# A hybrid decoder step with fp32 weights used as they land, in two column halves, with transfers of at most 1 MB

## The edit

The float32r parts and the passes that make them are gone. TensorE multiplies fp32 weights straight from the ring, which now has 20 slots. A unit is 128 rows of 1024 output columns: 40 tokens (stationary) run against columns 0 to 511 into output partitions 0 to 39, and against columns 512 to 1023 into partitions 64 to 103. Two neighbouring units travel in one transfer of 1 MB where both are of the same stream (`QUAD = 2`); in memory such a pair is laid out so that each partition reads 8 KB in one piece. The GLA and FoX weights of attention are applied to token-major x first (`mix_g`, `mix_f`), and the value weights after that, so values of all 264 tokens are never formed. The RMS norm's gain is multiplied into x at the start, its scale is applied to outputs. Gates and the merge are token-major. There are 488 units.

```diff
-RAW, SLOTS = 6, 5
-LEAD = SLOTS - 1
+HALF = 64
+ROWS = HALF + MINE
+WIDE = 512
+BLOCK = 2 * WIDE
...
+RING, QUAD = 20, 2
...
+    units = key(0) + key(1) + own("gq") + key(2) + own("gr", 0, 8) + key(3) + own("gr", 8) + key(4) + own("fq", 0, 8)
+    units += key(5) + own("fq", 8) + key(6) + own("ga0", 0, 8) + key(7) + own("ga0", 8)
+    units += [("gv", i) for i in range(KT)]
+    for n in range(4):
+        units += key(8 + n) + own("ga1", 4 * n, 4 * n + 4)
+    for job in ("pa0", "pa1", "gb0", "fv", "gb1", "pb0", "pb1", "wo0", "wo1"):
+        units += own(job)
     for b in range(FB):
+        units += own(f"gate{b}") + own(f"up{b}")
+        if 0 < b < FB - 1:
+            units += down(b - 1, 0) + down(b - 1, 1)
+    for n in range(NBLOCK):
+        units += down(FB - 2, n) + down(FB - 1, n)
...
+def loads():
+
+    out, u = [], 0
+    while u < UNITS:
+        n = 1
+        if 4 <= u < UNITS - 4:
+            for m in (2, QUAD):
+                same = u + m <= UNITS - 2 and len({of_turn(x) for x in PLAN[u:u + m]}) == 1
+                if u % m == 0 and same:
+                    n = m
+        elif u == UNITS - 4:
+            n = 2
+        out.append((u, n))
+        u += n
+    return out
...
-        raw = sb("weights_raw", [P, RAW, WIDTH])
-        high = sb("weights_high", [P, SLOTS, WIDTH], F32R)
-        low = sb("weights_low", [P, SLOTS, WIDTH], F32R)
+        ring = sb("weights", [P, RING, BLOCK])
...
-                if u >= RAW:
-                    sp.wait_ge(on["low_ready"], u - RAW + 1)
-                sp.dma_start(raw[:, u % RAW, :], source(u)).then_inc(landed[u % RAW], 16)
+                if first + n > RING:
+                    sp.wait_ge(on["units_done"], first + n - RING)
+                slot = first % RING
+                sp.dma_start(ring[:, slot:slot + n, :].rearrange("p n c -> p (n c)"), source(first, n)).then_inc(landed[slot], 16)
...
+            def halves(b, x, w, n, start, stop):
+                for a in range(2):
+                    done = add(psum[HALF * a:HALF * a + MINE, b, 0:n], x, w[:, a * n:a * n + n], start=start, stop=stop)
+                return done
...
+                unit = PLAN[u]
+                slot, value = LANDED[u]
+                pe.wait_ge(landed[slot], value)
+                w = ring[:, u % RING, :]
+                if unit[0] == "key":
...
+                    for m in range(8):
+                        k = 8 * i + m
...
+                        done = add(bank(n % 2, 0, T), w[:, m * P:m * P + P], xg[:, k, :], start=k == 0, stop=k == KT - 1)
+                elif unit[0] == "gv":
...
+                    for j in range(4):
+                        add(psum[strip(j), MIX, 0:DV], mix_g[:, k, strip(j)], w[:, DV * j:DV * j + DV], start=first, stop=last)
+                    for j in range(4):
+                        add(psum[strip(j, NT), MIX, DV:2 * DV], xg[:, k, 0:NT], w[:, DV * j:DV * j + DV], stop=last)
+                    for a in range(2):
+                        done = add(psum[HALF * a:HALF * a + ENDS, RIGHT, 0:P], mix_g[:, k, P:P + ENDS], w[:, P * a:P * a + P], start=first, stop=last)
...
+                else:
+                    b, n, k = unit[1:]
+                    pe.wait_ge(on["turns_read"], TURNS[f"hidden{b}"])
+                    a, m = divmod(k, rows_of(b) // 2)
+                    done = halves(n, hidden[:, b % 2, m, HALF * a:HALF * a + MINE], w, WIDE, b == 0 and k == 0, b == FB - 1 and k == rows_of(b) - 1)
                 done.then_inc(on["units_done"], 1)
...
+                        for n in range(2):
+                            k = 2 * i + n
+                            for s in range(2):
+                                last = add(bank(LEFT + i % 2, (P + ENDS) * n, P + ENDS), x_tok[:, s, P * k:P * k + P], mover_g[:, s, :],
+                                           start=s == 0, stop=s == 1)
```

More of the change, by code:

```diff
@@ L97, in plan @@
 def plan():
[L99 to L111, removed]
@@ L112, in plan, with key, own, down @@
-    for b in range(FB):
[L113 to L116, removed]
+    def key(n):
+        return [("key", n, i) for i in range(2)]
+    def own(job, a=0, z=None):
+        return [("own", job, i) for i in range(a, parts_of(job) if z is None else z)]
+    def down(b, n):
+        return [("down", b, n, i) for i in range(rows_of(b))]
@@ L119 @@
+    for n in range(NBLOCK):
+        units += down(FB - 2, n) + down(FB - 1, n)
+    return units
 PLAN = plan()
 UNITS = len(PLAN)
[L121 to L124, removed]
-AFTER = 8
[L128 to L150, removed]
@@ L176 @@
[L176 to L204, removed]
+AT = {u: n for n, u in enumerate(PLAN)}
@@ new lines, with of_turn @@
+KEYS = GH + FH
+KEY_END = [AT["key", n, 1] for n in range(KEYS)]
+END = {job: AT["own", job, parts_of(job) - 1] for job in JOBS}
+GV_END = AT["gv", KT - 1]
+DOWN_END = [AT["down", FB - 1, n, rows_of(FB - 1) - 1] for n in range(NBLOCK)]
+AFTER = 8
+def of_turn(unit):
+    if unit[0] == "key":
+        return unit[1] < GH
+    return unit[0] == "gv" or (unit[0] == "own" and unit[1] in ("gq", "gr", "pa0", "pa1"))
+def loads():
[12 more added lines that the diff above has]
+    return out
@@ new lines, with places @@
+LOADS = loads()
+def places():
+    landed, at, count, offsets = {}, {}, [0] * RING, [0, 0]
+    for u, n in LOADS:
+        slot, turn = u % RING, of_turn(PLAN[u])
+        assert slot + n <= RING
+        count[slot] += 1
+        for i in range(n):
+            landed[u + i] = (slot, 16 * count[slot])
+        at[u] = offsets[turn]
+        offsets[turn] += n
+    return landed, at, offsets
+LANDED, PLACE, (SHARED_UNITS, TURN_UNITS) = places()
+AT_NARROW, AT_SQUARES, AT_COLUMNS, AT_DECAY, AT_PAST = 1, 2, 4, 6, 13
@@ new lines @@
+AT_TOKENS = [16 + 2 * i for i in range(8)]
+AT_QK = KEY_END[GH - 1] + 5
+AT_MIX_G = [AT_QK + 6 + 4 * i for i in range(8)]
+AT_GLA = GV_END
+AT_LOGITS = [AT_GLA + 11, KEY_END[KEYS - 1] + 4]
+AT_MIX_F = [AT_LOGITS[1] + 8 + 2 * i for i in range(8)]
+AT_FOX = END["fv"]
+AT_NORM = END["wo1"] + 4
+AT_FINAL = END["gate1"]
+assert AT_MIX_G[7] + 2 < AT["gv", 0] and AT_MIX_F[7] + 2 < AT["own", "fv", 0]
+G_ATTN, G_FFN, G_GLA, B_GLA, B_FOX = 0, KT, 2 * KT, 2 * KT + 8, 2 * KT + 8 + GH
+G_ALL = B_FOX + 1
+C_IDENT = 0
@@ new lines @@
+C_PAIR = C_IDENT + P
+C_FF = C_PAIR + ROWS
+C_KEEP = C_FF + FH
+C_KEEP_S = C_KEEP + 2 * OWN
+C_MASK = C_KEEP_S + NT
+C_MASK_S = C_MASK + OWN
+C_PRIOR = C_MASK_S + NT
+C_ALL = C_PRIOR + T
+TURNS = {name: n + 1 for n, name in enumerate(["gq", "gr", "fq", "merged0", "merged1", "resid0", "resid1"] + [f"hidden{b}" for b in range(FB)])}
+READ = {job: J[job] // 2 + 1 for job in JOBS}
+HIDDEN_AT = [END[f"up{b}"] + 2 for b in range(FB)]
+DOWN_DONE = [AT["down", b, 1, rows_of(b) - 1] for b in range(FB)]
@@ L308, in hybrid_step, with table @@
         index = sb("index", [P, PAGES], I32)
[L309 to L315 removed]
+        def table(at, n, rows=P):
+            return tables[0:rows, at:at + n]
+        ident = table(C_IDENT, P)
+        prior = table(C_PRIOR, T)
+        of_rows, of_rows_neg, of_queries, of_samples = (columns[:, n:n + 1] for n in range(4))
+        of_keys = [columns[:, 4 + s:5 + s] for s in range(2)]
         psum = ctx.enter_context(nc.psum_tensor("banks", [P, 8, 512], F32))
[L318 to L319 removed]
+        TURN, MIX, LEFT, RIGHT = 4, 5, 6, 7
         def bank(b, a=0, n=512, rows=P):
@@ L629, in _ @@
-            for u in range(2, LEAD):
-                prepare(u)
-            act.dma_start(rules[:, :], rules_in).then_inc(on["rules_landed"], 16)
+                act.activation(squares[c], x_raw[:, 4 * c:4 * c + 4, :].rearrange("p k t -> p (k t)"), ACT.Square).then_inc(on["x_squared"], 1)
             for u in range(UNITS + AFTER):
-                decays(u)
-                values(u)
+                early(u)
                 gla(u)
-                for g in range(2):
-                    fox(u, g)
+                fox(u)
@@ new lines, in keys, with spread @@
+            def keys(u):
+                for n in range(KEYS):
+                    if u == max(KEY_END[n], AT_SQUARES + 1):
+                        dve.wait_ge(on["units_done"], KEY_END[n] + 1)
+                        out = gla_k[:, n, :] if n < GH else fox_k[:, n - GH, :]
+                        dve.tensor_tensor(out, bank(n % 2, 0, T), rstd_x[:, :], ALU.mult).then_inc(on["keys_ready"], 1)
+            def spread(out, first, by=None):
+                for a in range(2):
+                    last = by(out[:, first + TILES * a:first + TILES * a + TILES, :], a)
+                last.then_inc(on["turns_read"], 1)
@@ new lines, in ending @@
+            def ending(u):
+                for n in range(NBLOCK):
+                    if u == DOWN_END[n]:
+                        dve.wait_ge(on["units_done"], DOWN_END[n] + 1)
+                        dve.tensor_tensor(resid[0:ROWS, n, :], bank(n, 0, WIDE, ROWS), resid[0:ROWS, n, :], ALU.add).then_inc(on["down_added"], 1)
+                        dve.wait_ge(on["down_added"], n + 1)
```

(178 more changed lines are left out.)

1589 lines of the change are left out of this document (693 added, 896 removed).

## The program it belongs to

```python
D_MODEL, SEQ, DEC_BATCH, DEC_SEQ, D_FF = 2048, 256, 8, 8, 5632
z = rmsnorm(x, g_attn) @ w_in            # w_in: 2048 x 10264
gq, gk, gv, gr, ga1, fq, fk, fv, ff, gate_a, gate_b = jnp.split(z, offs, axis=-1)
log_a = log_sigmoid(ga1 @ w_gla_a2 + b_gla_a) / 16      # GLA: 4 heads, 128 x 256 state
lf = log_sigmoid(ff + b_fox_f)                          # FoX: 8 heads of 128
# GLA, chunk-wise, per head
attn = where(causal, q_dec @ k_inv.T, 0); o = q_dec @ S + attn @ v
# FoX: softmax(q k.T / sqrt(128) + c_t - c_s) @ v, samples also over 2 pages of a cache
merged = sigmoid(gate_a) * (o_gla @ w_pa) + sigmoid(gate_b) * (o_fox @ w_pb)
x = x + merged @ w_o
h = rmsnorm(x, g_ffn)
y = rmsnorm(x + (silu(h @ w_gate) * (h @ w_up)) @ w_down, g_final)
```

## The kernel as it stood

| what | value |
|---|---|
| time, median of 3 runs | 902.58 us (885.81 to 928.38) |
| profiled execution: span of the slowest core | 880.2 us (all cores 876.7 to 880.2) |
| fastest timed execution, beside that span | 885.81 us |
| busy, of the span | PE 733.8 us (83%), PEld 475.5 (54%), DVE 692.2 (79%), ACT 591.7 (67%), POOL 21.7 (2%) |
| moved by DMA | 264.92 MB, mean 301 GB/s |
| chain that ended last | PE 37%, DMA 37%, DVE 16%, ACT 7%, issue 2% |
| mean granted TensorE clock | 0.963 to 0.971 on the eight cores |

### Profiler output for the unedited kernel

One profiled execution on the slowest core, in us unless ns is written; L12 is line 12 of the kernel. 1 busy time (PEld: TensorE's weight loads), 2 busy tenths in 40 slices (PEclk: granted clock), 3 DMA queues, 4 the chain that ended last, 5 costly groups with the idle time before them and its releaser, 6 DMA issues.

```text
span 880.2 us, 10446 instructions; the slowest of 8 cores (876.7 to 880.2 us)
## 1 busy us (share of the span) xinstructions
PE 733.8 (83%) x3693; PEld 475.5 (54%) x3693; DVE 692.2 (79%) x794; ACT 591.7 (67%) x743; POOL 21.7 (2%) x33
## 2 busy tenths in 40 slices
PE   6799999999999999987768777777777777777774
PEld 5568888868888888643434333333333333333332
DVE  5657887759686878988888787887877888787886
ACT  6566667646575657777776777776776777677774
POOL 3400000000000000000000000000000000000000
PEclk8879999999999999998988999999999999999998
DMA  8977999979798989999999999999999999999992
GB/s 271 332 247 236 265 289 331 305 215 264 241 293 257 289 254 284 325 335 331 334 327 287 337 332 332 331 335 328 338 326 319 330 330 332 327 335 333 329 338 98
DMA packets 72995, 264.92 MB, mean 301 GB/s; under 512 B 8447, under 2 KB 8703, under 8 KB 72816
## 3 DMA queue, kind: packets, MB, share of 16 engines
q1 hardware_dynamic: 71280, 259.26, 91.6%
q0 software_dynamic: 1232, 3.65, 1.2%
q10 hardware_dynamic: 432, 1.36, 0.5%
HBM read 262.92 MB, written 1.31 MB: 300 GB/s over the span
## 4 chain that ended last, share of the span: by engine, by line
PE 37%; DMA 37%; DVE 16%; ACT 7%; issue 2%; SPq 0%; DVEq 0%; ACTq 0%
PE banks L974 36%; DMA weights_raw<-in_w_gate_up 20%; DVE weights_low L656 13%; DMA weights_raw<-in_w_down 10%; ACT weights_high L449 6%; DMA weights_raw<-in_w_gla 3%; DMA weights_raw<-in_w_out 3%; PE banks L977 1%; DMA weights_raw<-in_w_pb 1%; DVE whole L662 1%; DVE x_own L928 0%; ACT tok L555 0%; SPq L352 0%; SPq L357 0%; DVE area L872 0%
## 5 line engine op out<-in xcount | busy, mean ns | idle before, releaser
L656 DVE TENSOR_TENSOR weights_low<-weights_raw,weights_high 128x1024 fp32r<-128x1024 f32 x490 | 592.4, 1225 | 157.5 <-ACT weights_high L449 142.2
L449 ACT ACTIVATE weights_high<-weights_raw 128x1024 fp32r<-128x1024 f32 x490 | 511.2, 1055 | 195.6 <-DMA weights_raw<-in_w_gate_up 69.7
L974 PE MATMUL banks<-weights_high,parts_x 128*80 128x512 f32 x592 | 257.4, 435 | 115.0 <-DVE weights_low L656 101.1
L974 PE MATMUL banks<-weights_low,parts_x 128*80 128x512 f32 x592 | 239.9, 405 | 0.0
L974 PEld LDWEIGHTS banks<-weights_high,parts_x 128*80 128x80 f32 x592 | 90.2, 152 | 261.4 <-DVE weights_low L656 226.8
L974 PE MATMUL banks<-parts_x,weights_high 128*128 128x264 f32 x928 | 177.3, 290 | 6.6 <-DVE parts_x L952 3.9
L974 PEld LDWEIGHTS banks<-parts_x,weights_high 128*128 128x128 f32 x928 | 150.0, 193 | 15.4 <-issue 5.2
L974 PE MATMUL banks<-parts_x,weights_low 128*128 128x264 f32 x464 | 133.7, 288 | 0.0
L974 PEld LDWEIGHTS banks<-weights_low,parts_x 128*80 128x80 f32 x592 | 91.1, 154 | 28.9 <-issue 4.0
L974 PEld LDWEIGHTS banks<-parts_x,weights_low 128*128 128x128 f32 x464 | 89.2, 192 | 0.0
L974 PE MATMUL banks<-weights_high,parts_own 128*80 128x512 f32 x208 | 84.9, 408 | 0.0
(11 more groups left out here) (214 smaller groups left out, 343.3 us busy)
## 6 DMA issues: line engine op xcount, KB each, us to landing
weights_raw<-in_w_gate_up SPq DMA_DIRECT2D x176, 512.0 KB, 7.1
weights_raw<-in_w_down SPq DMA_DIRECT2D x88, 512.0 KB, 7.0
weights_raw<-in_w_gates SPq DMA_DIRECT2D x64, 512.0 KB, 6.3
weights_raw<-in_w_gla SPq DMA_DIRECT2D x48, 512.0 KB, 6.6
weights_raw<-in_w_fox SPq DMA_DIRECT2D x48, 512.0 KB, 6.4
weights_raw<-in_w_out SPq DMA_DIRECT2D x32, 512.0 KB, 6.6
weights_raw<-in_w_pa SPq DMA_DIRECT2D x16, 512.0 KB, 6.7
weights_raw<-in_w_pb SPq DMA_DIRECT2D x16, 512.0 KB, 6.8
```

Source lines behind the costliest of these rows:

```text
L449: act.activation(high[:, u % SLOTS, :], raw[:, u % RAW, :], ACT.Copy).then_inc(on["high_ready"], 1)
L656: dve.tensor_tensor(low[:, u % SLOTS, :], raw[:, u % RAW, :], high[:, u % SLOTS, :].bitcast(F32), ALU.subtract).then_inc(on["low_ready"], 1)
L974: return pe.matmul(out, lhsT, rhs, start=start, stop=stop, skip_group_check=True)
```

## Timing with the edit

The edit saved 7.7% of the run time.

The changed kernel takes 818.03 us (median of 4 runs, 816.64 to 818.5); the kernel before took 884.14 and 885.81 us. The ratio is 0.9228, 95% interval 0.9207 to 0.925: 7.7% faster. Executions in which some cores ran at a lower granted clock, up to 928.38 us for the kernel before, are left out of all times compared here, and for the one kernel that had no others (the ring of 10 slots, 864.2 to 868.37 us) the spans of its cores at the usual clock are compared with such spans of the other kernels.

A forecast was written before the change was run, and what follows sets the result against it. The prediction took the weight stream as the bound once TensorE leaves the path: 792 us of transfer, 15 us at the end, 8 us for start and early stalls and 3 us from span to time give 818 us, range 780 to 862.

The forecast's parts named there:

- Three float32r products made one fp32 product: TensorE, 100 to 300 us: three products per weight cost too much; one fp32 product with two passes takes TensorE off the path.
- Side-by-side halves: Each unit's two column halves, sent to different output partitions, run concurrently: 0.86 us a unit against 1.58 us of transfer.
- way to a slower kernel: Halves do not overlap: 448 units take 1.72 us each, keys 84 us, about 960 us; slower by over 2% given 0.05.
- The rate of the stream: Weight transfers: about 263 MB at 332 GB/s, 792 us; 1 MB transfers could give 340 GB/s and 785 to 800 us.
- Start and early stalls: Key and value units at the start, mostly covered by 20 slots (some 32 us of transfer); 8 us added with ring stalls.
- The end: After the last weight: stays near 15 us, as about 5 of the last 20 us are transfer.
- span to time: Addition from the kernel's span to its measured time: 3 us.

## Looking back

### Why the prediction was right, and which of its terms were off

The forecast was 818 us (780 to 862) and the time is 818.03 us. The direction and the picture of a kernel that waits for its weights held. The exact agreement is luck: two terms of about 20 us missed in opposite directions, and TensorE was relieved by another part of the change than the one named.

**The main cause.** The new arithmetic takes excess work from TensorE in the first 374 us. Before, TensorE was busy 273.5 of the 274 us from 100 to 374 us while weights arrived at 278 GB/s; after, that stretch ends near 300 us, at 302 GB/s. Against a steady 340 GB/s it cost 50 us before and 22 us after. With the ring and the transfers cut back to about what the old kernel had in flight (10 units, 512 KB each), the median span of a core fell from 879.1 to 837.3 us: 42 us for the arithmetic. The ten further slots gave 16 us (821.5), and the 1 MB transfers 8.5 us (813.0). The room for the ring comes from the same cut, since the slots of the split parts are gone. No run separates, within the 42 us, TensorE's smaller work from the vanished splitting passes. That these were costly where their lead was short is shown on the kernel before: with 3 slots of split parts in place of 5 it took 942.5 us, 56 us more.

**Three float32r products made one fp32 product: not what relieved TensorE.** The prediction blamed the three products per weight. Only keys and values had three; a 40-row unit had four float32r records in 0.93 us, and its four fp32 records, side by side, take 0.93 us too. A key unit became dearer, 3.65 us in place of 2.94. TensorE has less to do because values of all 264 tokens are no longer formed: 58 heavy units, 171 us, became 148 us of key, value and mixing products. The 23 us by which this is less are worked out from the timelines, and they are near the 28 us that the stretch gained; no run put the value products back.

**Side-by-side halves: right.** The prediction counted on the two column halves of a unit, sent to output partitions 0 to 39 and 64 to 103, running at once. It took that from two products to different output partitions that started 0.01 us apart, and put a unit at 0.86 us. It takes 0.93 us, below the 1.54 us of its transfer. With both halves on the same output partitions a record starts every 0.43 us instead of 0.23, and the kernel takes 992.04 us. The prediction's way to a slower kernel named this case and gave 960 us; its 1.72 us a unit was about right (four records of 0.43 us), its key units were 9 us short (93 against 84), and it left out 17 us in which TensorE was idle. The page TensorE: Matmul & The Clock Gate of the Trainium skill, in Measured speedup vs the span model, gives 2.38 times for three products in different column strips; the trace here agrees in kind, with 1.9 times for two halves (0.43/0.23).

**The rate of the stream: mis-sized.** The sum took 332 GB/s, 792 us for the weights. It was 340 GB/s, 775 us: about 17 us too much in the forecast. With 512 KB transfers and the same ring the stream ran at 333 GB/s, so the gain belongs to the longer transfers, and it brought 8 us of time (826 against 818). The prediction named 340 GB/s as possible and put it at 785 to 800 us; the rate came and the time did not, for the reason that follows. The HBM Reference of the Trainium skill, in Specifications (TRN2), puts a core's share at about 358 GB/s when both cores of a pair stream; the 340 GB/s here, with all cores streaming, stay below it.

**Start and early stalls: the step that failed.** The forecast added 8 us for the start and for stalls of the ring, on the ground that 20 slots mostly cover the key and value units, which take TensorE longer than their transfer. Measured against 340 GB/s the start and the stalls are 28 us: 5.5 in the first 20 us and 22.4 from 100 to 300, where PE is busy 197 of 200 us. The first 112 units hold 24 key units of 3.65 us each against 1.54 us of transfer. TensorE's first key unit starts at 14.5 us, but its second only at 21.7, after a wait of 3.5 us for VectorE's product of x and the gain, and the mixing products (27 us between 100 and 300 us) and the attention come on top, so TensorE is behind the stream until about 300 us. That is a lasting excess, and 20 slots, 31 us of stream, covered only part of it. With six of eight key products left out the dip vanished (329 to 338 GB/s) and the kernel took 802.9 us, 15 us less.

**The end: nearly right.** 15 us were forecast and 12 us lost after 790 us; span to time was 2 us in the profiled execution, 3 in the forecast.

**What was not weighed.** The ring appeared in the forecast as cover only. Its depth beyond the old run-ahead was worth 16 us, and with 6 slots and 512 KB transfers the kernel was at 861 us, the upper end of the range.

### What to carry to other kernels

Where weights stream through and each is used once, divide the span in two: bytes over the steady rate, plus each stretch's shortfall against that rate; the engine that is busy all through a stretch with a shortfall is the one to relieve. A deeper ring helped most in the first slots here (16 us for four, 16 us for the next ten) and did not remove a shortfall longer than itself. Read from the timeline what one unit costs that engine before and after: here the number of heavy units fell, and not the cost of one. Products with few stationary columns (40 here) are worth putting side by side in different output partitions; it was worth 174 us. A pass that prepares operands costs more than its time: it needs run-ahead of its own, and the memory of that run-ahead is taken from the ring.

### What the runs showed of the hardware that was not expected

- Longer transfers raise the rate of a stream that is already at a DMA share of 1.00: 333 GB/s with 512 KB transfers, 340 GB/s with 1 MB and 8 KB for each partition, on the same 20 slots.
- A product of 128 x 128 weights and 264 columns took TensorE 0.37 us as three float32r records (2.94 us for eight) and 0.46 us as one fp32 product of two records (3.65 us for eight).
- After some waits TensorE was slower for a while. In the run with 6 slots the key unit that followed 3.74 us of idle time took 5.51 us for 16 records at a granted clock of 0.79 from 110 to 118 us (a mix of the levels of 2.4 and 1.2 GHz), where the same unit in the changed kernel, with PE busy ahead of it, took 3.72 us at clock 1.00. In the changed kernel the key unit at 21.7 us, after 3.5 us of waiting, took 5.49 us at clock 0.70 from 21.6 to 27.2 us. Between 300 and 790 us of that kernel, 138 waits of at most 2.3 us left the clock at 0.99. A longer stall can thus cost more than its own length.
- Taking two of five slots for prepared operands from the kernel before cost 56 us (886.3 to 942.5), far more than the 3 us of stream time that the two units stand for.
